# Late modulation weights read in pairs of batches, at every other weight block

## The diff under test

A batch is skipped where `p` is even. Where `p` is odd it makes two turns and then two sets of rows, with the same matmuls as before. The first batch stays at `p` = 3, and the last rows come after `p` = 17 (block `e` = 1 of the pool branch) instead of 18. The two sets of rows of one batch read all four buffers. ScalarE's side does likewise: two times `ada_mod`, then two times `ada_copy`, each with its two loads.

```diff
                 def ada_batch(p):
 
-                    if p == 4:
+                    if p % 2 == 0:
+                        return
+                    if p == 5:
                         pe.wait_ge(S("mf"), NPOOL)
-                    if p >= 4:
+                    if p >= 5:
+                        ada_turn(p - 5)
                         ada_turn(p - 4)
-                    if p <= NA // 2 + 2:
+                    if p <= NA // 2 + 1:
                         if p == 3:
                             pe.wait_ge(S("mf"), 2)
                         ada_rows(p - 3)
+                        ada_rows(p - 2)
...
                 def ada_batch(p):
-                    if p >= 4:
+                    if p % 2 == 0:
+                        return
+                    if p >= 5:
+                        ada_mod(p - 5)
                         ada_mod(p - 4)
-                    if p <= NA // 2 + 2:
+                    if p <= NA // 2 + 1:
                         ada_copy(p - 3)
+                        ada_copy(p - 2)
```

## What the kernel has to compute

```python
mod = jnp.einsum('bd,de->be', c, p['ada_w'][l]) + p['ada_b'][l]
sh1, sc1, g1, sh2, sc2, g2 = jnp.split(mod[:, None, :], 6, axis=-1)
h = layer_norm(x) * (1.0 + sc1) + sh1
mix, s_shift, s_wkv, s_pool = token_mixer(h, shift_st[l], wkv_st[l], pool_st[l], pos0, l, p)
x = layer_norm(ALPHA * x + (1.0 + g1) * mix, p['ln1_w'][l], p['ln1_b'][l])
h2 = layer_norm(x) * (1.0 + sc2) + sh2
ff, s_conv = conv_ffn(h2, conv_st[l], l, p)
x = layer_norm(ALPHA * x + (1.0 + g2) * ff, p['ln2_w'][l], p['ln2_b'][l])
# in token_mixer:
gate_pool, gate_rwkv = jnp.split(proj[..., D_SHIFT + D_POOL:], 2, axis=-1)
merged = jax.nn.sigmoid(gate_pool) * y_pool + jax.nn.sigmoid(gate_rwkv) * y_rwkv
```

## The kernel as it stood

| | |
|---|---|
| median of 3 runs | 1125.6 us (1125.36 to 1127.3) |
| span of the profiled execution | 1123.1 us |
| TensorE busy | 1078.1 us, 96% of the span |
| VectorE busy | 711.7 us, 63% |
| ScalarE busy | 493.9 us, 44% |
| granted TensorE clock from 502 to 620 us | 1.00 |
| DMA share from 502 to 586 us, in stretches of 7 us | 0.56 to 1.21 |

### One profiled run, no edit

One profiled execution on the slowest core, in us unless ns is written; L12 is line 12 of the kernel. 1 busy time (PEld: TensorE's weight loads), 2 busy tenths in 40 slices (PEclk: granted clock), 3 DMA queues, 4 the chain that ended last, 5 costly groups with the idle time before them and its releaser, 6 DMA issues.

```text
span 1123.1 us, 35037 instructions
## 1 busy us (share of the span) xinstructions
PE 1078.1 (96%) x15522; PEld 1014.0 (90%) x15522; DVE 711.7 (63%) x1164; ACT 493.9 (44%) x814; POOL 86.5 (8%) x144
## 2 busy tenths in 40 slices
PE   4889999999999999999999999999999999999996
PEld 3878888888888888899999999999999999999996
DVE  5566677686776765469915566777776677722236
ACT  1465354463644534353333343665544545422221
POOL 0002203031130302000000000000000000000000
PEclk9899999999999999999999999999999999999998
DMA  9720202112020302189886642142323333262221
GB/s 324 228 78 5 65 4 65 41 27 65 4 65 7 97 4 60 40 245 237 251 233 184 225 132 92 55 130 84 110 79 95 93 95 95 84 185 85 85 61 76
DMA packets 188271, 117.69 MB, mean 105 GB/s; under 512 B 6709, under 2 KB 180427, under 8 KB 187986
## 3 DMA queue, kind: packets, MB, share of 16 engines
q1 hardware_dynamic: 158341, 100.63, 30.3%
q10 hardware_dynamic: 29788, 14.90, 4.9%
HBM read 108.39 MB, written 7.31 MB: 103 GB/s over the span
## 4 chain that ended last, share of the span: by engine, by line
PE 55%; DVE 2%; ACT 0%; issue 0%; DVEq 0%; ACTq 0%
PE PJ L235 34%; PE BB L235 10%; PE PJ L1718 4%; PE PJ L227 2%; PE BB L1630 1%; PE BB L227 1%; DVE XP L2350 0%; DVE XP L2347 0%; PE BB L1825 0%; PE BB L1614 0%; PE BB L1711 0%; PE BB L1834 0%; PE BB L1637 0%; ACT HR L2004 0%; PE PJ L1730 0%
## 5 line engine op out<-in xcount | busy, mean ns | idle before, releaser
L235 PE MATMUL PJ<-Hh,Wh 128*128 128x260 f32 (+1 forms) x1152 | 249.1, 297 | 3.1 <-DVE Hl L514 2.9
L235 PE MATMUL PJ<-Hl,Wh 128*128 128x260 f32 (+1 forms) x1152 | 233.7, 284 | 0.0
L235 PE MATMUL PJ<-Hh,Wl 128*128 128x260 f32 (+1 forms) x1152 | 232.7, 283 | 0.0
L235 PEld LDWEIGHTS PJ<-Hh,Wh 128*128 128x128 f32 x1152 | 177.1, 189 | 16.5 <-issue 8.3
L2153 DVE TENSOR_TENSOR Wl<-RAW,Wh 128x1024 fp32r<-128x1024 f32 (+2 forms) x101 | 117.0, 1160 | 100.8 <-ACT Wh L1886 97.6
L235 PEld LDWEIGHTS PJ<-Hh,Wl 128*128 128x128 f32 x1152 | 179.4, 189 | 0.0
L235 PEld LDWEIGHTS PJ<-Hl,Wh 128*128 128x128 f32 x1152 | 178.9, 189 | 0.0
L1886 ACT ACTIVATE Wh<-RAW 128x1024 fp32r<-128x1024 f32 (+2 forms) x101 | 101.8, 1008 | 159.0 <-PE PJ L235 130.8
L1401 POOL TENSOR_TENSOR MO<-BP,CST 128x512 f32<-128x512 f32 x40 | 62.1, 1559 | 293.1 <-DVE KP L1264 243.1
L2532 DVE SCALAR_TENSOR_TENSOR ACC<-ACC,CP 128x512 f32<-128x512 f32 x88 | 66.1, 751 | 24.3 <-ACT ACC L2101 22.7
L235 PE MATMUL BB<-Hh,Wh 128*128 128x260 f32 x352 | 71.5, 284 | 0.3 <-PEq L241 0.3
(11 more groups left out here) (423 smaller groups left out, 2154.3 us busy)
## 6 DMA issues: line engine op xcount, KB each, us to landing
RAW<-in_w_in_dram SPq DMA_DIRECT2D x46, 512.0 KB, 5.0
RAW<-in_ffn_up_dram SPq DMA_DIRECT2D x44, 512.0 KB, 3.9
AD<-in_ada_w_dram ACTq DMA_DIRECT2D x21, 512.0 KB, 6.4
RAW<-in_ffn_down_dram SPq DMA_DIRECT2D x16, 512.0 KB, 4.0
AW<-in_ada_w_dram SPq DMA_DIRECT2D x2, 2048.0 KB, 14.1
RAW<-in_w_branch_rwkv_dram SPq DMA_DIRECT2D x8, 512.0 KB, 4.1
RAW<-in_w_out_dram SPq DMA_DIRECT2D x8, 512.0 KB, 4.1
RAW<-in_ada_w_dram ACTq DMA_DIRECT2D x7, 512.0 KB, 4.9
```

Source lines behind the costliest of these rows:

```text
L235: mm = pe.matmul(out[:, b, 0:nb[b]], w[:, slot, kw, :], x[:, kx, c0:c0 + nb[b]], start=first and w is Wh and x is xh, stop=last and w is Wl)
```

## Timing with the edit

The kernel needs nearly the same time, 0.42% more.

With the change the kernel takes 1130.76 us (median of 6 runs, 1128.09 to 1132.85), against 1125.48 us before (6 runs). The ratio is 1.0042, with a 95% interval of 1.0028 to 1.0056: slower by 3 to 6 us.

What follows compares the result with a forecast made beforehand. The prediction took TensorE to bound the kernel here. Its terms, -1.5 (switches) + 1.8 (first batch) + 1.9 (pool branch) = +2.2 us, gave 1127.8 us, range 1125.0 to 1131.0.

Steps and rivals of the forecast that it cites:

- That TensorE bounds this part of the kernel, and a wait goes straight to the end: From 502 to 605 us the chain of waits stays on TensorE; any wait in a batch goes to the end.
- Fewer switches save 1.5 us: Blocks behind a batch: a switch costs about 0.18 us; batches fall from 17 to 9, which saves 1.5 us.
- The first batch waits 1.8 us for its fourth buffer: Block 3: the second set wants the fourth buffer at 502.8, it lands at 504.6, a wait of 1.8 us.
- The end, in the pool branch, waits 3.0 us for 1.1 before: After block 15 the last four loads go together: waits of about 1.8 and 1.2 us, against 1.1 before.
- Between the gate blocks, 12 us lie between batches, and four loads should fit: Gate blocks: four loads should fit in the 12 us between batches; the sum has no wait for them.
- The way to a faster kernel: Loads land earlier, switches save 0.3 us each: about 1123 us; chance of faster by over 0.2% is 0.14.

## Review

### Why the prediction was right in direction and short in size

**The main cause.** The change is slower because each batch now wants all four weight buffers at once, so that TensorE, which bounds the kernel here, waits for their loads: 7.4 us in the profiled execution against 1.1 us before. With the refills left out the changed kernel took 1124.24 us (ratio to the kernel before 0.9989), with refills of half the bytes 1123.13 us (0.9994), where the change takes 1130.76 us (1.0042). The forecast was 1127.8 us.

**That TensorE bounds this part of the kernel, and a wait goes straight to the end: right.** The late modulation, from its first rows to its last turn, grew by 6.5 us, and so did the distance of the two traces behind it. With the second pair of refills of each batch issued from another queue, the first of them some 8 us late, waits rose to 15.9 us and the time to 1143.19 us.

**Fewer switches save 1.5 us: right** (8 x 0.18 is 1.44). With no refills in either kernel, the paired one saved 1.76 us beside its one wait.

**The first batch waits 1.8 us for its fourth buffer: right.** It waited 1.61 us in the change, and 1.16 to 1.80 us in the other kernels with the same start. Refills can't win it back, since it is the first load of that buffer. With no refills it cost 1.69 us, about all that the fewer switches save.

**The end, in the pool branch, waits 3.0 us for 1.1 before: right as a total, and that partly by luck.** The last batch waited 0.51 + 2.50 us, where 1.8 + 1.2 were forecast. The forecast's own inputs (pairs issued 1.5 and 4 us after the batch, 7.4 us to land, 6.4 us of work between, 1.0 us for the first set) don't give its 3.0: counted from the end of that batch they give 2.5 + 1.5 = 4.0 us, from its start 0.5 + 1.5 = 2.0. In the trace the last load went out 0.7 us after the batch's end, as the queue had little to hold it, and took 9.6 us to land; the two errors nearly cancel. With single batches put back from block 15 on, the waits there were 1.12 + 0.11 us, and the kernel took 1125.66 us (ratio 1.0020, 1.0003 to 1.0038).

**"Between the gate blocks, 12 us lie between batches, and four loads should fit": this step failed.** In the profiled execution the second set of rows waited 1.71 us at gate block 11 and 1.07 us at block 15. The forecast gave no landing time for this step. Pairs mostly took 4 to 7 us in the trace before, but those issued at 573 and 580 us took 9 to 12.5 us, and the one issued at 574.02 landed only 0.1 us before its rows. As four, loads landed late elsewhere too: the last one after block 9 was begun at 551.2 us, held back in the queue, and landed at about 562.9. The bytes are the same, but they go out in 4 to 8 us, once in 14 us, instead of two loads every 7 us: at 572 to 576 us the DMA engines stood still, and from 582 us they were full. With the refills halved neither wait was there. The one at block 11 is not in every execution: with nothing changed up to there, another profile did not have it. How much of these two comes from the stores of the wkv state that share the engines is open; with those stores cut to an eighth both were gone and the ratio was 1.0023 (1.0010 to 1.0036), but one profile of each can't tell that from chance.

**A term was missing: the clock.** The forecast priced waits as waits. After the wait of 2.50 us the granted clock was 0.51 to 0.63, the lower of its two levels (1.2 GHz) for most of the time until 607 us, and the rows and blocks there took 1.5 us more. The Trainium skill (TensorE: Matmul & The Clock Gate, "Part 1: The HAM clock gate") says that the throttled state is the default and that activity releases it; the trace agrees, in that within the late modulation the clock fell only behind TensorE's waits and came back under steady work.

**The sum.** -1.8 (switches) + 6.3 (waits, 7.4 for 1.1) + 1.5 (clock) = 6.0 us, where the late modulation grew by 6.5; most of the rest is that two sets of rows parted by a wait take 2.1 us and run together 1.88. The forecast was +2.2 us. Of the 4.3 us that it lacks in this execution, 2.8 are the two waits at the gate blocks and 1.5 the clock. Over the runs the change costs 3 to 6 us, less than in the profiled execution, which had the wait at block 11 and lies 1.7 us above the median.

**The way to a faster kernel**, loads that land early because less is in flight and about 1123 us, was not open to this kernel. With half the bytes or no refills in flight the medians were 1123.13 and 1124.24 us, but by ratio (0.9994 and 0.9989) neither is clear of the kernel before.

### What to carry to other kernels

Work that is batched to spare an engine's switches also batches its loads. Where the buffers are all taken by one batch, there is nothing left to load into while it waits, and the same bytes must land in less time: price the burst by all its bytes and by what else is in flight then, not by the landing time of the smaller group that the old trace shows. Look at the slowest landings there, and not at the usual ones. Price a wait of TensorE by what the clock takes behind it, too.

### What the runs showed of the hardware

- Issuing a load can hold the issuing queue for long while other loads are in flight: two refills took about 1.0 us to issue as a first pair and 1.68 to 6.99 us (8.66 us in the kernel with single batches at the end) as the second pair of a burst. The DMA share was 0.74 in part of such a hold, so the engines need not be full. After block 15 the second pair took 3.33 us, and 1.34 us with refills of half the bytes. ScalarE's copies behind it waited; no wait of TensorE was seen to come from that.
- A load's landing time can stay long when its bytes are halved, if others share the engines: after block 13 a refill of 256 KB took 10.8 us, where refills of 512 KB took 8.4 to 12.0 us. The DMA engines had a share of 0.45 and moved 62 GB/s in its first 2 us, and were about full with other traffic after that; what slowed them at first is open.
- A wait of about the same length can cost the clock in one execution and not in another. After the first wait, 1.61 us in the change, the two blocks took 11.71 us; after 1.80 us in the kernel with single batches at the end they took 13.19 us, with a granted clock of 0.50 at 506 to 508 us.
